# A chunked delta-rule mixer: lower-half block products for the first chunk, and eight weight halves moved from the last head to four earlier ones

## The edit

For chunk 0, `blocks` and the transpose of T issue only the matmul for the lower 64 rows of the output (`HALF_OF[0]`); the upper 64 rows of the five PSUM banks are set to zero once at the start, and TensorE waits for that before its first matmul. There are nine such matmuls in a head. In the plan of the fills, the narrow halves in gaps 5 to 8 of the last head are gone, and heads 0, 4, 8 and 12 have two more narrow halves in gap 5. The halves keep their order among themselves, and their number is the same.

```diff
@@ -120,7 +120,8 @@
     (ONE, ONE, "NNNN", "NNNN", "NNNN", "NNNN", "", ""))
 G_PLAN = ("11", "11", "11", "11", "11", "11", "NN", "11", "11", "11", "NN", "11", "11", "NN", "11", "11", "11", "11", "11",
           "NN")
-G_PLAN_LAST = ("", "NN", "NN", "NN", "NN", "NN", "NN", "NN", "NN", "", "", "", "", "", "", "", "", "", "", "")
+G_PLAN_MORE = G_PLAN[:5] + ("NN11",) + G_PLAN[6:]
+G_PLAN_LAST = ("", "NN", "NN", "NN", "NN") + 15 * ("",)
 
 D_FIRST = {2: 0, 15: 0}
 
@@ -147,7 +148,7 @@
 _delta = job("branch_gdn", 0)
 G_ENDS = []
 for _h in range(GDN_HEADS):
-    _plan = list(G_PLAN if _h < GDN_HEADS - 1 else G_PLAN_LAST)
+    _plan = list(G_PLAN_LAST if _h == GDN_HEADS - 1 else G_PLAN_MORE if _h % 4 == 0 else G_PLAN)
     if _h >= 2:
         _plan[0] += "DD"
     if _h == GDN_HEADS - 1:
@@ -379,7 +380,7 @@
 
         names = """const_in consts_in wide_read narrow_read weighed wide_in raw_in narrow_out turned narrow_in
             norm_sq norm_ss norm_std norm_rec normed
-            zeroed sp_act sp_part csum row_exps colps colcp gcs_out rows_in srows_in s_masked
+            cleared zeroed sp_act sp_part csum row_exps colps colcp gcs_out rows_in srows_in s_masked
             k_tap q_tap v_tap silu_done kq_sqd kq_ss kq_root kq_rec qn_done kn_done vt_done kt_done kk_done vb_done kd_done
             gm_done e_done qg_done
             x_done at_done xt_done b_done bt_done lt_done p1_done b2_done b2s_done b4_done b4s_done p2_done
@@ -407,6 +408,7 @@
         G = nc.gpsimd
 
         HALF = (slice(0, HB), slice(HB, Q))
+        HALF_OF = (HALF[1:], HALF, HALF)
 
         def at_half(c):
             return slice(c * HB, (c + 1) * HB)
@@ -500,7 +502,7 @@
 
             def blocks(out, full, by, c, full_is_lhsT):
 
-                for g in HALF:
+                for g in HALF_OF[c]:
                     lhsT, rhs = (full[:, c, g], by) if full_is_lhsT else (by, full[:, c, g])
                     last = mm(out[g, :], lhsT, rhs, start=True, stop=True)
                 return last
@@ -774,6 +776,7 @@
                 fill(19)
 
 
+            pe.wait_ge(K["cleared"], 5)
             pe.wait_ge(K["const_in"], 16)
             for part in range(4):
                 pe.wait_ge(K["norm_sq"], part + 1)
@@ -1210,6 +1213,8 @@
                         take_in(TURN_AT[i])
                 done[0] = max(done[0], upto)
 
+            for bank in m:
+                V.memset(bank[0:HB, 0:HB], 0.0).then_inc(K["cleared"], 1)
             V.memset(rows[0:64, 5:10, :], 0.0).then_inc(K["zeroed"], 1)
             V.memset(rows[0:64, 10, :], 0.0).then_inc(K["zeroed"], 1)
             V.memset(rows[0:64, 11, :], 1.0).then_inc(K["zeroed"], 1)
```

## The program it belongs to

```python
n = rmsnorm(h);  proj = n @ w_in                   # h: 16 meta tokens + 256 tokens, D = 2048
for each of 16 GDN heads, for each chunk of tokens:
    lm   = tril(kb @ k.T * decay, -1)
    tinv = inverse(I + lm)
    u, w = tinv @ (v * beta), tinv @ (kb * exp(g))
    # serial over the chunks: v_new = u - w @ S ; o = ... ; S = S * dl + kd.T @ v_new
m = sig(g1) * (y_ssd @ w_branch_ssd) + sig(g2) * (y_gdn @ w_branch_gdn)
h = h + m @ w_out
q = rmsnorm(h) @ w_query                           # routing: top 16 of 128 x 128 keys, 8 heads
h = h + sum_k gate_k * gelu(down[idx_k] . h) * up[idx_k]
```

## Baseline

| | before |
|---|---|
| median of 3 runs | 1046.36 us |
| profiled execution: its time | 1040.51 us |
| profiled execution: span, slowest core | 1038.7 us (all cores: 1026.6 to 1038.7) |
| TensorE busy | 913.0 us, 88% |
| VectorE busy | 492.9 us, 47% |
| ScalarE busy | 258.9 us, 25% |
| DMA moved | 287.27 MB, mean 277 GB/s |
| ring loads | x386, 512.0 KB each, 9.5 us from issue to landing |
| small block products (line 505), matmul busy, output in ps_high | 66.9 us |
| narrow matmuls (line 577), busy | 117.1 us |

### Its profile

How to read it: one execution, slowest core, us unless ns; L and a number is a source line. 1 busy time by engine, 2 the same in 40 slices (tenths; PEclk the granted TensorE clock), 3 DMA queues, 4 the chain that set the end, 5 groups by cost and what they waited for, 6 DMA issues and landing times.

```text
span 1038.7 us, 23878 instructions; the slowest of 8 cores (1026.6 to 1038.7 us)
## 1 busy us (share of the span) xinstructions
PE 913.0 (88%) x10357; PEld 562.5 (54%) x10357; DVE 492.9 (47%) x1279; ACT 258.9 (25%) x621; POOL 98.9 (10%) x138
## 2 busy tenths in 40 slices
PE   6999999998999999999999999999867658766665
PEld 4666757675766666765676666666534232222221
DVE  4533243224555556455655565654521555433442
ACT  2412213023333333232334233333300111000001
POOL 0010000000000000000000000000000044323210
PEclk9999999999999999999999999999967855555555
DMA  9997979668879999899877797776999999999996
GB/s 274 341 233 255 332 237 322 194 192 263 269 198 285 260 282 277 244 281 289 244 228 222 233 280 233 230 253 190 323 333 333 332 329 344 338 335 340 342 334 238
DMA packets 69785, 287.27 MB, mean 277 GB/s; under 512 B 7984, under 2 KB 8176, under 8 KB 61488
## 3 DMA queue, kind: packets, MB, share of 16 engines
q1 hardware_dynamic: 59040, 214.46, 64.5%
q0 software_dynamic: 10464, 71.05, 22.6%
q10 hardware_dynamic: 176, 0.23, 0.1%
HBM read 285.34 MB, written 0.36 MB: 275 GB/s over the span
## 4 chain that ended last, share of the span: by engine, by line
PE 71%; DMA 18%; DVE 5%; issue 5%; ACT 1%; POOL 0%; SPq 0%; POOLq 0%; DVEq 0%; ACTq 0%
PE ps_low L498 39%; DMA ring<-up,arena 12%; PE ps_low L577 8%; PE ps_high L505 5%; DMA ring<-w_stream 5%; PE ps_high L498 3%; PE ps_low L566 3%; DVE arena L1359 2%; PE ps_low L571 2%; PE ps_high L907 2%; PE ps_low L505 1%; PE ps_low L914 1%; PE ps_high L639 1%; PE ps_low L693 1%; DMA arena<-xT 1%
## 5 line engine op out<-in xcount | busy, mean ns | idle before, releaser
L498 PE MATMUL ps_low<-arena,ring 128*64 128x272 f32 x3392 | 444.1, 396 | 2.2 <-issue 2.2
L498 PEld LDWEIGHTS ps_low<-arena,ring 128*64 128x64 f32 x3392 | 244.8, 137 | 108.0 <-issue 21.1
L577 PE MATMUL ps_low<-ring,arena 128*32 128x256 f32 x1664 | 117.1, 408 | 15.6 <-DMA ring<-w_stream 12.9
L1759 DVE SCALAR_TENSOR_TENSOR arena<-arena,ps_high 128x2048 f32<-128x2048 f32 x32 | 73.2, 2288 | 99.4 <-PE ps_high L907 95.8
L914 PE MATMUL ps_low<-ring,arena 128*32 128x512 f32 x256 | 61.9, 1058 | 52.3 <-DMA ring<-up,arena 46.8
L1292 DVE SCALAR_TENSOR_TENSOR arena<-arena 128x272 f32<-128x272 f32 (+1 forms) x216 | 87.7, 431 | 4.7
L577 PEld LDWEIGHTS ps_low<-ring,arena 128*32 128x32 f32 x1664 | 48.0, 114 | 61.6 <-DMA ring<-w_stream 24.6
L907 PE MATMUL ps_high<-hf_hl,token_of 64*128 64x512 f32 x128 | 66.3, 667 | 8.5 <-DVE arena L1759 8.5
L907 PEld LDWEIGHTS ps_high<-hf_hl,token_of 64*128 64x128 f32 x128 | 36.9, 318 | 65.1 <-issue 33.3
L505 PEld LDWEIGHTS ps_high<-arena 128*64 128x64 f32 x1600 | 58.6, 138 | 24.0 <-issue 10.2
L940 ACT COPY arena<-ps_low 128x272 f32<-128x272 f32 x51 | 19.7, 387 | 205.0 <-PE ps_low L498 205.0
(11 more groups left out here) (259 smaller groups left out, 949.4 us busy)
## 6 DMA issues: line engine op xcount, KB each, us to landing
ring<-w_stream SPq DMA_DIRECT2D x386, 512.0 KB, 9.5
arena<-w_stream SPq DMA_DIRECT2D x16, 512.0 KB, 10.8
arena<-gcs_scratch POOLq DMA_DIRECT2D x16, 192.0 KB, 8.9
arena<-xT SPq DMA_DIRECT2D x4, 544.0 KB, 8.5
arena<-const SPq DMA_DIRECT2D x1, 950.5 KB, 15.1
arena<-gcs_scratch POOLq DMA_DIRECT2D x1, 512.0 KB, 16.1
arena<-down,arena POOLq DMA_INDIRECT x32, 32.3
ring<-up,arena POOLq DMA_INDIRECT x32, 34.4
```

The costliest lines, as they stand in the source:

```text
L498: last = mm(out[g, :], lhsT[:, g], rhs, start=start, stop=stop)
L577: last = mm(out[i * OWN:(i + 1) * OWN, 0:COLS], tokens, w[:, i * COLS:(i + 1) * COLS], start=(part == 0), stop=(part == KT - 1))
L1759: V.scalar_tensor_tensor(out=rows_in, in0=rows_in, scalar=1.0, in1=ps_high[:, :], op0=ALU.mult, op1=ALU.mult, accum_out=acts[:, t:t + 1]). ...
```

## Forecast, written ahead of the run

TensorE was taken to bound the heads, and weight loads through the ring the projections behind them. The last head starting 3 us earlier plus 10 us of ring loads made 13 us: 1033 us, range 1025 to 1041.

## Timing with the edit

Faster: a run takes 1.3% less time than it did.

The changed kernel takes 1033.82 us (median of 5 runs) where the kernel before takes 1046.36 us; the ratio is 0.9872, with a 95% interval of 0.9851 to 0.9893. Executions in which the cores of one die ran at a lower clock are counted in the medians in us and left out of all ratios, intervals and spans here. Timed again, on the chip of the last three experiments, it was 1029.2 against 1043.75 us, ratio 0.9878, interval 0.9852 to 0.9904. The profiled executions are 1040.51 us before and 1034.29 us after. The first is faster than every run behind the 1046.36 us (1045.5 to 1046.7), so the two profiles show only half of the difference; the median of the eight cores' spans goes from 1032.7 to 1027.9 us.

The account below looks back on a forecast made before the run.

Parts of the forecast that it names:

- the term that the prediction called the larger one: Behind the last head's start: eight halves of 0.524 MB fewer to load, 12.4 us at 339 GB/s, 10 us kept.
- a ring that is full for a moment: Last head, gaps 5 to 8: nothing is read there, so 2 us are taken off the 12.4 us.
- the step on the products: Heads: nine matmuls fewer save at most 0.67 us a head; 0.45 us kept, 6.8 us over the 15 heads.
- The 77 ns a matmul: Block products in the heads: twelve matmuls take 0.92 us, 77 ns each, the start for pricing the nine removed.
- the way to a slower kernel: Lone lower-half matmuls as slow as pairs, last head 4 us later, DMA engines losing the saving: about 1050 us; slower 0.05.
- the step on the moved halves: Earlier heads: two narrow halves cost 1.00 us of TensorE, so the four moved pairs give back 4.0 us.
- start 3 us earlier: Last head: starts about 3 us earlier, from 6.8 us saved on products and 4.0 us given back for moved halves.

Follow-up runs that it names:

- the last three experiments: Changed kernel timed again, 1029.2 us; changed kernel with 128 more TensorE instructions in front, 1038.94 us; kernel before with the same 128, 1049.18 us.

## Afterwards

### Why the prediction was right in its total, and where it was wrong

**The total.** 1033 us was forecast, 1033.8 us was measured, 12.5 us below the kernel before. The main cause is the term that the prediction called the larger one: eight 512 KB loads fewer between the last head and the end of the query projection, where the ring of weight buffers is the bound. With them moved to earlier heads, the two projections behind the heads fell from 68.0 to 60.8 us and the last head from 27.7 to 26.1 us, 8.8 us together on the median core. The forecast was 12.4 us for the bytes at the full DMA rate, less 2 for a ring that is full for a moment, so 10. Three single changes show that it is loads and buffers and not TensorE's work. Moving the halves alone, with all block products left in, shortened the projections by 8.7 us. Cutting the eight loads to 8 KB in the kernel before made it 5.7 us faster (ratio 0.9945, interval 0.9924 to 0.9965) and the projections 4.5 us shorter; the buffers stayed taken, so the DMA engines rested for part of the time that was saved. Leaving out most of their products but not their loads changed nothing (ratio 1.0009, interval 0.9994 to 1.0024).

**Where the step on the products failed.** The prediction priced the nine matmuls for the upper 64 rows that each head loses at 0.45 us a head, 6.8 us over 15 heads. The shortest heads fell from 30.79 to 30.72 us: 0.07 us, 1 us in all, and the lower-half products alone gave a ratio of 0.998 (0.9958 to 1.0002). The upper and the lower 64 rows are computed side by side in two sets of columns of the array, and only one set lost work. In one group of products 36 records took 1.06 us, and 30, one of them of other work, take 1.08, since the lower rows still have their 18 records at 0.059 us each. The average cost of a matmul in a row of pairs was taken for the gain from leaving one of a pair out. The 77 ns a matmul that it started from are too high even as an average: the group's 24 records start within 0.70 us, or 58 ns a matmul, and the rest of its 0.92 us is the time until the last has ended. The Trainium skill says in "TensorEngine Tiling (Array Packing)", Key Properties, that different tiles can load weights and multiply in parallel. The trace agrees, with 0.029 us a record for both sets together and 0.059 for one. One part of the way to a slower kernel that the prediction named, that the lone lower-half matmuls take as long as the pairs did, came true.

**Where the step on the moved halves failed.** The eight halves were priced at their matmuls, 4.0 us over the heads. They cost about 6.8. For each head take the shortest time that any core shows in any trace with the same plan and the same products, and the 15 heads add up to 470.1 us with the plan of before and 475.9 us after; with the 1 us of the products that is 6.8 us for the halves. With the halves alone moved, TensorE's waits for VectorE and ScalarE rose from 7.2 to 9.8 us on one core, as more heads end with a wait for the norm of the output (11 such waits instead of 7); these 2.6 us and the 4.0 us of matmuls are nearly the 6.8. So the last head did not start 3 us earlier, as forecast, but at about the same time: the 15 heads take 478.3 us before and 478.8 after.

**What made up for it.** By these shortest times the 15 heads should have become 5.8 us longer. They did not, because on the median core they took 8.2 us (478.3 - 470.1) more than the shortest times before, and only 2.9 us (478.8 - 475.9) more after. Of the 8.2, 4.0 are standstills, in which TensorE waits for nothing but a late block of its own instructions, and 2.5 are time lost while the granted clock was at half (one minus the granted share, summed); on five of the eight cores 1.6 or 1.7 of that fall in head 0, with no standstill of over 0.2 us in it. After the change the two are 1.6 and 0.9. The rest is not put down to anything. With the halves moved and the products left as pairs, the whole loss was about 10.6 us (487.5 against 476.9, the 475.9 and the 1 us of the products), with the lower-half products alone 8.3 us. So neither part takes the standstills away, and both together leave few. This is most of why 4.5 us (halves alone) and 2.1 us (products alone, within the noise) do not add up to the 12.7 us of both, measured on another chip. The standstills strike the cores unevenly, and the time is that of the slowest. In the second timing of both kernels the median core's span fell by 9.8 us (1035.0 to 1025.2), and the spread between fastest and slowest core from 12.5 to 7.0 us (medians over the runs), which gives the other 3 us.

The prediction had nothing on this, so its total was in part luck. Its own terms as measured, heads 5.8 us longer and the part behind them 8.8 us shorter, come to 3 us, or 1043 us, outside its range of 1025 to 1041. The 5.3 us (8.2 less 2.9) that the standstills and the clock gave back, and the smaller spread, made up the difference.

**What stays open.** That the places hang on the count of instructions is shown: 128 instructions put in front moved them by half a block and took 2.8 us from the heads of the kernel before. That TensorE waits there for a 16 KB block of instructions is shown too: all 215 standstills of over 0.2 us in the heads of the nine traces end 0.97 to 1.63 us after such a packet. Why the changed kernel has so few is not: shifted in the same way, it still lost only 3.4 us. That they repeat when a whole number of heads holds a whole number of 16 KB blocks (two heads and seven blocks before, three heads and ten with the products alone) is argued, and no run tried it. Nor was it shown what makes a block late, such as a ring load in the way.

### What to carry to other kernels

Where a ring of weights runs dry at the end, move whole buffers of work from the place with too many loads to one with bandwidth to spare; the gain is at most bytes over rate (8.8 of 12.4 us here), it needs the buffers freed as well as the bytes saved, and the work costs more than its matmuls where it goes (6.8 us against 4.0). Where two halves of the array work side by side, count the records of each half, and price a removal by the fuller one. And look at what the waits call "issue" on the busiest engine, on all cores: it was 0.8 to 8.1 us of 478 before and 0 to 3.0 after, more than the block products gave (1 us), and it changed with edits that had nothing to do with it.

### What the runs showed of the hardware

In the kernel before TensorE stood still for up to 3.3 us in a stretch of short matmuls though every semaphore had come, at points that are multiples of about 125.7 matmul and weight-load pairs apart and the same on every core. Behind one of 2.9 us the granted clock was 0.50 to 0.55 for some 6 us. In the DMA view of that core a 16 KB packet of the instruction queue falls into the 1 us after the start of this standstill (706.4 to 707.4 us):

```profile
q8 instruction: 1, 0.02, 5.9%
```

The Trainium skill states in "Runtime: NRT & Kernel Launch", Instruction fetch mechanics, that each engine's instructions come in 16 KiB blocks of 256 and that the cost of crossing a block is mostly hidden. The trace agrees with the block: 1.34 MB in 82 packets, and points about 251 matmuls and weight loads apart, with the waits between not counted. It agrees that most crossings are hidden: of some 53 in the heads of the kernel before, two to seven on each core stood still for over 0.2 us. What is not hidden came to 0.8 to 8.1 us a core.

256 waits on a semaphore that had come are not free: with them TensorE's first matmul began at 17 us instead of 7 to 9.5, and the first head some 9 us later.
